# Three PSUM banks for the side work of an FFN and mixer pipeline, smaller background copies, and other slots for the last two mixers

## What was changed

Side groups take turns on PSUM banks 4, 5 and 6; the sum of squares of the projection goes to bank 7 in steps 12 to 14, and in the tight steps the projection's squares are summed by an ordinary side group, `fin` of a new kind "o", from the eight `sqn` tiles. Within a slot the scores (`sc`) come after all other pieces. The statistic of the FFN output (`yn`) stands at the end of its own step instead of the first slot of the next. In the tight steps most pieces get other slots. The copy of x is cut into 24 pieces over steps 2 to 9. Casts of the later weights start in step 2 instead of step 1, down weights in halves, in slots 0 to 10 and 21 to 29 only.

```diff
 def recurrence_pieces(pl, z, tight):
-    at(pl, 0, ("yn", z))
     for m in range(8):
-        n = m // 2 if tight else m
+        n = m // 3 if tight else m
...
-    at(pl, 5 if tight else 10, ("fin", "mx", z))
+    at(pl, 4 if tight else 10, ("fin", "mx", z))
...
-        at(pl, 6 + q // 2 if tight else 11 + q, ("nr", "mx", z, q))
+        at(pl, 4 + q // 2 if tight else 11 + q, ("nr", "mx", z, q))
...
-        cv = 11 + 2 * c if tight else (17, 19, 22, 24)[c]
-        at(pl, 9 + c // 2 if tight else 16 + c, ("lp", z, c))
+        cv = 8 + 2 * c if tight else (17, 19, 22, 24)[c]
+        at(pl, 6 + c if tight else 16 + c, ("lp", z, c))
 def attention_pieces(pl, i, tight):
...
-        n = 15 + b if tight else 3 + 2 * b
+        n = 12 + b + b // 2 if tight else 3 + 2 * b
         at(pl, n, ("sc", i, b))
         at(pl, n + 1 if tight else n + 2, ("ex", i, b))
         at(pl, n + 2 if tight else n + 3, ("nm", i, b))
-        at(pl, n + 3 if tight else n + 5, ("tr", i, b))
+        at(pl, min(n + 4, 22 + b // 2) if tight else n + 5, ("tr", i, b))
         if b % 2:
-            at(pl, n + 4 if tight else n + 6, ("pv", i, b // 2))
+            at(pl, min(n + 5, 23 + b // 2) if tight else n + 6, ("pv", i, b // 2))
 def finish_pieces(pl, i, tight):
...
-        at(pl, 30 if tight else 2 + m, ("op", i, m))
-    at(pl, 30 if tight else 10, ("opend", i))
+        at(pl, 28 + m // 4 if tight else 2 + m, ("op", i, m))
+    at(pl, 30 if tight else 10, ("fin", "o", i) if tight else ("opend", i))
 def side_pieces(s):
...
+    at(pl, 30, ("yn", s))
...
-    if s == 8:
-        at(pl, 5, ("xcopy",))
+    if 2 <= s < 10:
+        for n in range(3):
+            at(pl, (5, 24, 28)[n], ("xcopy", n, s - 2))
 def schedule():
...
-            out += side.get(n, [])
+            here = side.get(n, [])
+            out += [p for p in here if p[0] != "sc"] + [p for p in here if p[0] == "sc"]
 def cast_plan():
...
-        chunks += [("w_" + st, "wgu" + st, j) for j in range(NJ)] + [("w_" + st, "wd" + st, m) for m in range(8)]
+        chunks += [("w_" + st, "wgu" + st, j, 0, 2048) for j in range(NJ)]
+        chunks += [("w_" + st, "wd" + st, m, h * HJ * 128, HJ * 128) for m in range(8) for h in range(2)]
...
+    slots = (0, 2, 4, 6, 8, 10, 21, 23, 25, 27, 29)
     for n, chunk in enumerate(chunks):
-        plan.setdefault((1 + 3 * n // 30, 3 * n % 30), []).append(chunk)
+        plan.setdefault((2 + n // 11, slots[n % 11]), []).append(chunk)
 # emit: tensor
             def open_group(*group):
                 n = len(groups)
-                if n >= 2:
-                    pe.wait_ge(*free[n % 2][groups[n - 2]])
+                if n >= 3:
+                    pe.wait_ge(*free[n % 3][groups[n - 3]])
                 groups.append(group)
-                return ps[4 + n % 2]
+                return ps[4 + n % 3]
 # emit: scalar, the projection
-                ac.activation(out=mixed(i)[:, m, :], in_=ps[4 + b][:], func=AF.Copy)
+                if i >= 3:
+                    ac.activation(out=sqn[m][:], in_=ps[4 + b][:], func=AF.Square).then_inc(*S["osq"]("o", i, m))
+                    ac.activation(out=ycat[:, m, :], in_=ps[4 + b][:], func=AF.Copy).then_inc(*free[b]("op", i, m))
+                    return
+                ac.activation(out=y[:, m, :], in_=ps[4 + b][:], func=AF.Copy)
 # emit: gpsimd
-            def xcopy():
-                po.dma_start(out=z_save[0:128, :], in_=xs[13]).then_inc(*S["xcp"](13))
-                po.dma_start(out=z_save[128:256, :], in_=xs[14]).then_inc(*S["xcp"](14))
-                po.dma_start(out=z_save[256:384, :], in_=xs[15]).then_inc(*S["xcp"]("last"))
+            def xcopy(n, m):
+                cols = slice(NT * m, NT * (m + 1))
+                po.dma_start(out=z_save[128 * n:128 * (n + 1), cols], in_=xs[13 + n][:, cols]).then_inc(*S["xcp"](n, m))
```

More of the change, by code:

```diff
@@ L60, in recurrence_pieces @@
         return
-    at(pl, 5 if tight else 10, ("fin", "mx", z))
+    at(pl, 4 if tight else 10, ("fin", "mx", z))
     for q in range(4):
-        at(pl, 6 + q // 2 if tight else 11 + q, ("nr", "mx", z, q))
+        at(pl, 4 + q // 2 if tight else 11 + q, ("nr", "mx", z, q))
     if z >= SAVE0 - 1:
-        at(pl, 8 if tight else 15, ("hst", z))
+        at(pl, 5 if tight else 15, ("hst", z))
     for c in range(4):
-        cv = 11 + 2 * c if tight else (17, 19, 22, 24)[c]
-        at(pl, 9 + c // 2 if tight else 16 + c, ("lp", z, c))
+        cv = 8 + 2 * c if tight else (17, 19, 22, 24)[c]
+        at(pl, 6 + c if tight else 16 + c, ("lp", z, c))
         at(pl, cv, ("cv", z, c))
@@ L78, in attention_pieces @@
     for c in range(4):
[L79 to L82, removed]
+        at(pl, 10 + c // 2 if tight else c // 2, ("q", i, c))
+    at(pl, 12 if tight else 1, ("k", i))
+    at(pl, 12 if tight else 2, ("v", i))
+    at(pl, 18 if tight else 2, ("hl", i))
     for b in range(8):
-        n = 15 + b if tight else 3 + 2 * b
+        n = 12 + b + b // 2 if tight else 3 + 2 * b
         at(pl, n, ("sc", i, b))
@@ L87, in attention_pieces @@
         at(pl, n + 2 if tight else n + 3, ("nm", i, b))
-        at(pl, n + 3 if tight else n + 5, ("tr", i, b))
+        at(pl, min(n + 4, 22 + b // 2) if tight else n + 5, ("tr", i, b))
         if b % 2:
-            at(pl, n + 4 if tight else n + 6, ("pv", i, b // 2))
+            at(pl, min(n + 5, 23 + b // 2) if tight else n + 6, ("pv", i, b // 2))
     for c in range(4):
-        at(pl, 20 + c if tight else 10 + 2 * c, ("gp", i, c))
-        at(pl, 24 + c // 2 if tight else 12 + 2 * c, ("yc", i, c))
+        at(pl, 19 + c if tight else 10 + 2 * c, ("gp", i, c))
+        at(pl, 22 + c // 2 if tight else 12 + 2 * c, ("yc", i, c))
     for kk in range(4):
-        at(pl, 26 if tight else 19, ("sq", "ln", i, kk))
-    at(pl, 26 if tight else 20, ("fin", "ln", i))
+        at(pl, 24 if tight else 19, ("sq", "ln", i, kk))
+    at(pl, 25 if tight else 20, ("fin", "ln", i))
     for q in range(2):
-        at(pl, 27 if tight else 21, ("nr", "ln", i, q))
+        at(pl, 25 if tight else 21, ("nr", "ln", i, q))
 def attention_end(pl, i, tight):
     for kk in range(4):
-        at(pl, 27 if tight else 26, ("sq", "la", i, kk))
-    at(pl, 28 if tight else 27, ("fin", "la", i))
+        at(pl, 26, ("sq", "la", i, kk))
+    at(pl, 27, ("fin", "la", i))
     for q in range(2):
-        at(pl, 28 if tight else 28 + q, ("nr", "la", i, q))
+        at(pl, 27 if tight else 28 + q, ("nr", "la", i, q))
 def finish_pieces(pl, i, tight):
-    at(pl, 9 if tight else 15, ("zg", i))
+    at(pl, 8 if tight else 15, ("zg", i))
     for m in range(8):
-        at(pl, 30 if tight else 2 + m, ("op", i, m))
-    at(pl, 30 if tight else 10, ("opend", i))
+        at(pl, 28 + m // 4 if tight else 2 + m, ("op", i, m))
+    at(pl, 30 if tight else 10, ("fin", "o", i) if tight else ("opend", i))
     for m in range(8):
@@ L127, in side_pieces @@
             at(pl, 12 + m if s else m, ("xload", s + 1, m))
-    if s == 8:
-        at(pl, 5, ("xcopy",))
+    if 2 <= s < 10:
+        for n in range(3):
+            at(pl, (5, 24, 28)[n], ("xcopy", n, s - 2))
     for i in range(NMIX):
         if s == att_pass(i) - (i < 3):
-            at(pl, 22 if i < 3 else 9, ("hg", i))
+            at(pl, 22 if i < 3 else 5, ("hg", i))
         if s == att_pass(i):
@@ L158, in schedule @@
             out.append(("gu", s, n) if n < NJ else ("down", s, n - NJ) if n < NJ + 8 else ("yend", s))
-            out += side.get(n, [])
+            here = side.get(n, [])
+            out += [p for p in here if p[0] != "sc"] + [p for p in here if p[0] == "sc"]
     last = NSTEP - 1
-    out.append(("yn", last))
     for m in range(8):
@@ L207, in cast_plan @@
 def cast_plan():
-    chunks = [("w_in", "win", n) for n in range(4, 14)] + [("w_o", "wo", n) for n in range(8)]
+    chunks = [("w_in", "win", n, 0, 1024) for n in range(4, 14)] + [("w_o", "wo", n, 0, 1024) for n in range(8)]
     for st in "AB2":
-        chunks += [("w_" + st, "wgu" + st, j) for j in range(NJ)] + [("w_" + st, "wd" + st, m) for m in range(8)]
-    plan = {(0, 4 + 4 * n): [("w_lru", "win", n)] for n in range(4)}
+        chunks += [("w_" + st, "wgu" + st, j, 0, 2048) for j in range(NJ)]
+        chunks += [("w_" + st, "wd" + st, m, h * HJ * 128, HJ * 128) for m in range(8) for h in range(2)]
+    plan = {(0, 4 + 4 * n): [("w_lru", "win", n, 0, 1024)] for n in range(4)}
+    slots = (0, 2, 4, 6, 8, 10, 21, 23, 25, 27, 29)
     for n, chunk in enumerate(chunks):
-        plan.setdefault((1 + 3 * n // 30, 3 * n % 30), []).append(chunk)
+        plan.setdefault((2 + n // 11, slots[n % 11]), []).append(chunk)
     return plan
@@ L278, in emit @@
     for chunks in casts.values():
-        for group, _, _ in chunks:
+        for group, *_ in chunks:
             cast_total[group] = cast_total.get(group, 0) + 1
@@ L333, in emit @@
         S |= {n: Signal(stack.enter_context(nc.semaphore(n)), known.get(n, {}), 16) for n in DMA_SIGNALS}
```

(40 more changed lines are left out.)

## The computation

```python
def swiglu(x, w_gu, w_down):
    gate, up = jnp.split(x @ w_gu, 2, axis=-1)          # 1024 -> 2 x 2816
    return (jax.nn.silu(gate) * up) @ w_down            # 2816 -> 1024

def hybrid_mixer(h, ...):
    proj = h @ w_in                                     # 1024 -> 1792
    x_lru, gate_lru, q, k, v = ...
    y_lru = rg_lru(x_lru, ...) * gelu(gate_lru)         # conv of width 4, gates, scan over time
    y_attn = sliding_window_sink_attention(q, k, v, sinks)   # window 128, 8 heads, 2 of k and v
    y = concat([rms_norm(y_lru), rms_norm(y_attn)])
    return y @ w_o

def reference(x, ...):
    x = x + 0.5 * rms_norm(swiglu(rms_norm(x), ffn1))
    x = x + rms_norm(hybrid_mixer(rms_norm(x)))
    x = x + 0.5 * rms_norm(swiglu(rms_norm(x), ffn2))
```

## Baseline

| | before |
|---|---|
| time, median of 3 runs | 3021.73 us (3011.99 to 3078.37) |
| time of the profiled execution | 3017.97 us |
| its span, slowest core | 3016.4 us |
| TensorE matmuls, busy | 2649.1 us (88%), 12120 of them |
| VectorE busy | 1550.6 us (51%) |
| ScalarE busy | 1492.3 us (49%) |
| bytes moved by DMA | 532.39 MB, mean 176 GB/s |

### Profiler output for the unedited kernel

The page is one execution under the profiler, slowest core; times in us unless marked ns, Lnnn a source line. Parts: engine busy times, 40 slices in busy tenths (PEclk is TensorE's granted clock), DMA queues, the critical chain, the costliest instruction groups (busy, mean ns, idle before and its releaser), DMA issues.

```text
span 3016.4 us, 41644 instructions; the slowest of 8 cores (2999.2 to 3016.4 us)
## 1 busy us (share of the span) xinstructions
PE 2649.1 (88%) x12120; PEld 1160.9 (38%) x12120; DVE 1550.6 (51%) x2468; ACT 1492.3 (49%) x2450; POOL 126.4 (4%) x198
## 2 busy tenths in 40 slices
PE   5898999999999995999989888888889987796887
PEld 2343444444344442344434333333333433242333
DVE  2244556555455543554546635735745555356262
ACT  2134563746455462545365755655654646446521
POOL 1211000000000000000000000000000000000000
PEclk9999999999999997999999999999999998898988
DMA  8999868787977879888987843544455653372443
GB/s 173 183 206 213 207 185 201 190 211 185 206 187 192 199 196 178 209 208 213 213 227 203 215 136 126 172 136 126 152 166 190 191 185 88 91 250 77 121 140 112
DMA packets 204617, 532.39 MB, mean 176 GB/s; under 512 B 29008, under 2 KB 35280, under 8 KB 201360
## 3 DMA queue, kind: packets, MB, share of 16 engines
q1 hardware_dynamic: 155952, 417.23, 45.0%
q0 software_dynamic: 48448, 112.50, 23.0%
HBM read 549.88 MB, written 127.66 MB: 225 GB/s over the span
## 4 chain that ended last, share of the span: by engine, by line
PE 65%; DMA 14%; ACT 8%; DVE 7%; issue 6%; SPq 1%; DVEq 0%; ACTq 0%; POOL 0%; POOLq 0%
PE ps L441 19%; PE ps L411 18%; PE ps L419 16%; PE ps L396 7%; DMA s_ring<-bgu 5%; DMA s_ring<-wgu 3%; PE ps L457 2%; DMA bgu<-s_ring 2%; DMA s_ring<-bwin 1%; ACT L674 1%; DMA s_ring<-wd 1%; DVE s_sg L782 1%; PE ps L427 1%; ACT s_sqn L623 1%; DVE s_hseq L873 1%
## 5 line engine op out<-in xcount | busy, mean ns | idle before, releaser
L411 PE MATMUL ps<-s_hnf,s_ring 128*128 128x512 bf16 x3168 | 792.0, 394 | 90.8 <-DMA s_ring<-bgu 56.3
L419 PE MATMUL ps<-s_hnf,s_ring 128*128 128x512 bf16 x3168 | 759.1, 383 | 0.0
L441 PE MATMUL ps<-s_act,s_ring 128*128 128x512 bf16 x3168 | 727.2, 386 | 28.3 <-DVE s_act L788 17.3
L782 DVE SCALAR_TENSOR_TENSOR s_sg<-s_sg,ps 128x512 f32<-128x512 f32 x396 | 271.5, 685 | 783.9 <-ACT s_sg L580 783.7
L580 ACT ACTIVATE s_sg<-ps 128x512 f32<-128x512 f32 x396 | 235.7, 595 | 565.8 <-PE ps L411 556.2
L411 PEld LDWEIGHTS ps<-s_hnf,s_ring 128*128 128x128 bf16 x3168 | 312.2, 100 | 505.3 <-issue 176.6
L441 PEld LDWEIGHTS ps<-s_act,s_ring 128*128 128x128 bf16 x3168 | 311.4, 99 | 419.2 <-issue 66.8
L419 PEld LDWEIGHTS ps<-s_hnf,s_ring 128*128 128x128 bf16 x3168 | 313.4, 99 | 385.7 <-issue 21.8
L788 DVE TENSOR_TENSOR s_act<-ps,s_sg 128x512 bf16<-128x512 f32 x396 | 273.9, 692 | 97.2 <-PE ps L419 76.8
L396 PE MATMUL ps<-s_hnm,s_ring 128*128 128x512 bf16 x832 | 203.7, 390 | 43.9 <-DVE s_sm L892 18.2
L623 ACT ACTIVATE s_sqn<-s_X 128x512 bf16<-128x512 f32 x272 | 168.2, 624 | 111.0 <-DVE s_X L798 75.9
(11 more groups left out here) (125 smaller groups left out, 2007.7 us busy)
## 6 DMA issues: line engine op xcount, KB each, us to landing
s_ring<-bgu SPq DMA_DIRECT2D x297, 512.0 KB, 5.9
s_ring<-bd SPq DMA_DIRECT2D x216, 352.0 KB, 3.7
s_ring<-bwin SPq DMA_DIRECT2D x114, 256.0 KB, 5.0
s_X<-xs SPq DMA_DIRECT2D x104, 256.0 KB, 8.5
s_ring<-bguB SPq DMA_DIRECT2D x44, 512.0 KB, 5.1
s_ring<-wgu POOLq DMA_DIRECT2D x33, 512.0 KB, 13.7
z_save<-s_X SPq DMA_DIRECT2D x32, 512.0 KB, 6.4
bgu<-s_ring SPq DMA_DIRECT2D x22, 512.0 KB, 9.6
```

What stands on the lines that cost most here:

```text
L411: ins = pe.matmul(bg[:], lhsT=w[:, kk * 256:kk * 256 + 128], rhs=hnf[s % 2][:, kk, :], start=(kk == 0), stop=(kk == 7))
L419: ins = pe.matmul(bu[:], lhsT=w[:, kk * 256 + 128:kk * 256 + 256], rhs=hnf[s % 2][:, kk, :], start=(kk == 0), stop=(kk == 7))
L441: ins = pe.matmul(ps[m % 4][:], lhsT=w[:, kk % HJ * 128:(kk % HJ + 1) * 128], rhs=act[:, kk, :], start=(kk == 0), stop=(kk == NJ - 1))
L782: ve.scalar_tensor_tensor(out=sg[j % 2][:], in0=sg[j % 2][:], scalar=1.0, in1=ps[2 * (j % 2)][:], op0=ALU.add, op1=ALU.mult).then_inc(*S[" ...
```

## Timing with the edit

Change in run time: -4.2%.

The changed kernel takes 2888.3 us (median; range 2886.4 to 2901.5), the kernel before 3013.5 us on the same chip: a ratio of 0.9583 with a 95% interval of [0.9559, 0.9607], 4.2% or about 125 us faster. The profiled execution took 2886.4 us with a span of 2884.8 us. Some executions fall into a slower state, with a lower granted clock on some cores, and all ranges and ratios here leave them out.

The account below looks back on a forecast made before the run. TensorE was taken to set the time, busy almost without a break in a plain step and losing time in three places; 3022 - 32 - 8 - 50 - 15 = 2917 us, with a range of 2865 to 2965 us.

Parts of the forecast that it names:

- The copy of x in step 8: In step 8, whole copies make weight loads late and cost TensorE 37 us; in 24 pieces they should hide: about -32 us.
- The casts taken out of step 1: In step 1, where DMA is at its limit, taking out the ten casts should give about -8 us.
- The attention in steps 11 to 14: In the attention of steps 11 to 14, the third bank and the early normalization should give -15 us.
- Steps 15 and 16: New slots, third bank and early projection remove a third of the 74 us lost per step: -25 each, -50 in all.
- The strongest way to the other side: Casts and copy pieces delay weight loads some 3 us in twelve steps, +36; steps 15 and 16 gain nothing: about 3026 us.

## Afterwards

### Why the prediction was right in sum, and where its mechanism was wrong

The forecast was 2917 us, a gain of 105 us on the 3022 us then known, with a range of 2865 to 2965 us; the time was 2888.3 us, a gain of 125 us on 3013.5 us. Direction and range held. Of its four terms, one was far too small and one was right in size for a wrong reason.

**The main cause is the third PSUM bank for the side groups.** The kernel before with that bank alone, and the moves that it needs, took 0.9722 of the time, some 84 of the 125 us (95% interval: 61 to 107 us). The changed kernel with two banks again took 2944.9 and 2952.2 us, some 60 us more, and its last two mixer steps went from 226 us back to 247 and 250. With two banks a group has to wait until the group two places earlier has left its bank, and in a mixer step that group may be a score pair, a transposed block or a gate, whose readers on VectorE and ScalarE stand in queues behind other work. TensorE takes its pieces in order, so the FFN's matmuls behind the waiting group stood still as well. In step 13 the bank alone took the waits of TensorE for a bank from 19.5 to 4.2 us, and its idle time from 32.5 to 19.6 us; in step 16 the idle time went from 49.9 to 37.2 us, and the granted clock, a mean over the stretch between its levels of 1.2 and 2.4 GHz, rose from 0.88 to 0.91 of full speed, with which the same 904 matmuls became 5 us shorter.

On idle time of this kind the Trainium skill, in "Perfetto Trace Analysis" (Identifying Performance Opportunities, Optimization Strategy), says that a gap which repeats on the engine that should be saturated can mean too little SBUF or PSUM for the next tile. The runs agree: one bank more, 84 us.

Term by term:

- *The copy of x in step 8, forecast -32 us.* Right. With the copy in pieces as the only change the kernel took 0.9911 of the time, 27 us less, and step 8 went from 176.4 to 139.8 us. The step had the same casts and loads, so the rival, that moving the casts clears it, falls. Three whole copies took 44.7 us each (median) to land and weight loads beside them stood on the chain of waits for 33.9 and 32.1 us; pieces of 256 KB landed in 11.8 us. Cutting and spreading were not tried apart.
- *The casts taken out of step 1, forecast -8 us.* Right in direction; the step lost 14 us (145.2 to 131.2), and step 10 lost 8, while step 4, which has 11 casts for 10 and three pieces of the copy beside them, got 6 us longer. The row that was read for it, 100 to 200 us at DMA share 1.01, lay mostly in step 0, whose end is at 182.6 us and whose length did not change (148 us). No run has the casts alone; they are told by exclusion: step 1 has 131 us in every kernel with the new cast plan and 143 to 146 us in every kernel without it. Of the 125 us the bank alone and the copy alone leave 125 - 84 - 27 = 14 us, which agrees, but the interval of the 84 us is too wide to show it.
- *The attention in steps 11 to 14, forecast -15 us.* This is the step that failed. The steps lost 6, 18, 21 and 1 us, 46 in all, and with the bank alone 6, 21, 21 and 1. The forecast rested on no row and put the third bank at nearly nothing in these steps. The list of waits had it: in step 13 the named waits add up to 32.8 us, all of the 32.5 us for which TensorE stood idle, and 19.5 us of them are waits for a bank. Over steps 12 and 13 the idle time went from 34.9 and 32.5 us to 24.9 and 19.6, and the matmuls became 4 and 7 us shorter at a higher clock.
- *Steps 15 and 16, forecast -50 us from the new slots, the bank and the projection beside the last down matmuls together.* The steps lost 17 and 23 us, so the size was nearly right, but that is luck: the bank did it, and the slots had no part in it. With the old slots and three banks these steps took 221.0 and 225.7 us, and the kernel 0.9556 of the time; with the new slots and two banks they took 247.5 and 250.4 us, which is where they had been. The statement that scores over eleven slots, the earlier recurrence and the early projection remove waits is refuted: with three banks step 16 had 38.3 us of idle TensorE time with the new slots and 34.4 us with the old. The largest wait that was named for these steps, 23.9 us for squares, is a wait for data, and it stayed (21.2 us).
- *Scores last in a slot, and the earlier statistic.* Each undone alone, with three banks, left steps 12 and 13 within 3 us (204.7 and 204.3 us; 206.4 and 201.9 us). Step 16 was then 7 and 4 us longer in the profiled execution, which the time of the kernel does not show.

The strongest way to the other side had two halves. Weight loads late by 3 us in twelve steps showed up mainly in one step (step 4, +6 us); elsewhere the plain steps were 2 us longer at most. That the earlier attention stages in steps 15 and 16 bring no gain came true; the bank brought it in their place.

One remainder is open. With two banks and all else new, steps 12 and 13 took 215 us, 7 to 10 us less than before. With two banks the scores' order, the early statistic or the sums in bank 7 may matter; no run separates them.

### What to carry to other kernels

When one engine runs several kinds of work in one fixed order, count the buffers that the small groups share before moving the groups about: a group that waits for its bank stops all that stands behind it, and one bank taken from a reduction that could share another was worth more here than all new placements. In the list of waits, sort those for a bank from those for data, and check that the list adds up to the idle time of the window: a third bank can take only the first kind. Cut a large background copy into pieces that land in about the time of the loads beside it, and spread them over steps that have room; here the two were done together.

### What the runs showed of the hardware

Whole copies within DRAM held up the loads of another queue: while three of them were under way, two stretches of 33.9 and 32.1 us on the chain of waits were 512 KB weight loads, whose median to landing in that step is 9.8 us, although the loads are issued by SyncE and the copies by GpSimd. From 1150 to 1184 us of the kernel before, the queue of GpSimd (q0) and that of the loads (q1) had these packets, MB and shares of the time of the 16 DMA engines:

```profile
q0 software_dynamic: 150, 5.74, 92.8%
q1 hardware_dynamic: 151, 0.55, 8.2%
```

At the same place of step 8 with the copy in pieces, from 1159.3 to 1193.3 us:

```profile
q0 software_dynamic: 1133, 2.24, 51.9%
q1 hardware_dynamic: 1366, 4.55, 48.6%
```

In the trace's record of single packets, 87 of the 150 carried 65536 bytes of a copy and took 5.7 us each (median), while a load's packet of 4096 bytes took 0.17 us; the copies' packets with pieces carried 4096 bytes. The Trainium skill, "DMA: Bandwidth & Descriptors" (Queues, rings and completion order), says that each DMA engine takes turns between its queues packet by packet. The trace agrees: 150 packets to 151, so that the loads had half of the turns and 8.2% of the time. The same bytes in 24 pieces left no wait for a weight load over 2.1 us in that step. The same page (Bandwidth) advises transfers of 1 MiB and more; here pieces of 256 KB, spread over eight steps, made the kernel 27 us faster, because TensorE was waiting for other transfers and not for these.

In this kernel a stall cost twice. In step 8 TensorE's idle time fell by 30 us and its 593 matmuls became 7 us shorter, as the granted clock of the step rose from 0.88, a mean between its two levels, to the full 2.4 GHz.
